# Expert weights of tokens 0-127 summed in DRAM by indirect DMAs instead of by matmuls of one-hot matrices

### What does this kernel compute?

```python
def peer_ffn(h, w_q, sub_keys, u, v):
    ht = h.reshape(T, D)
    q = (ht @ w_q).reshape(T, PEER_HEADS, 2, PEER_HALF)
    scores = jnp.einsum('thcd,hckd->thck', q, sub_keys)
    s1, i1 = lax.top_k(scores[:, :, 0], PEER_TOPK)
    s2, i2 = lax.top_k(scores[:, :, 1], PEER_TOPK)
    cand_s = (s1[..., :, None] + s2[..., None, :]).reshape(T, PEER_HEADS, PEER_TOPK * PEER_TOPK)
    cand_i = (i1[..., :, None] * PEER_N_KEYS + i2[..., None, :]).reshape(...)
    top_s, pos = lax.top_k(cand_s, PEER_TOPK)
    idx = jnp.take_along_axis(cand_i, pos, axis=-1)
    g = jax.nn.softmax(top_s, axis=-1)
    ...
        act = jax.nn.gelu(jnp.einsum('pd,phkd->phk', hb, u[ib]))
        return jnp.einsum('phk,phkd->pd', g * act, v[ib])
```

### What was edited?

The weights of tokens 128-255 are still made by one-hot matmuls (32 groups per layer in place of 64). Those of tokens 0-127 go through DRAM. GpSimd clears an array of 8 MB per layer (16 DMAs of 512 KB, issued after the sinks of the attention). The top-k, before in one pass over 16 units, now runs in three rounds of 4, 4 and 8 units; the first two rounds are tokens 0-127. After each of these, GpSimd issues 64 indirect DMAs (per head and rank, 128 values of 4 bytes) that add the weights to the cells (expert, token), and waits after each 16. Then it fetches the array in 16 parts of 512 KB into two tiles that lie over `h_hi`, and VectorE multiplies each part into A within stage V, once per eight blocks, the first part before V starts. The softmax's Exp and its table loads come three times a layer instead of once. The free block from which the scratch begins moves from 112 to 114.

```diff
-N_GROUPS = SEQ // 4
+N_GROUPS = P // 4
+ROUND_HEADS = (4, 4, 8)
+N_ROUNDS = len(ROUND_HEADS)
+ROUND_UNIT = [sum(ROUND_HEADS[:r]) for r in range(N_ROUNDS)]
+BUILD_BLOCKS, SOFT_BLOCKS = 2, 2
+ROUND_AT = [6 * ROUND_UNIT[r] + (BUILD_BLOCKS + SOFT_BLOCKS) * r for r in range(N_ROUNDS)]
...
+        spread_w = [nc.dram_tensor(f"spread_w{l}", (P, KEYS, P), F32, kind="Internal").ap() for l in range(DEPTH)]
...
@@ mix_gpsimd
+                if layer == 0:
+                    pool.memset(zeros[:], 0.0).then_inc(zeros_set, 1)
+                    pool.wait_ge(zeros_set, 1)
+                for i in range(16):
+                    pool.dma_start(spread_w[layer][8 * i:8 * i + 8].rearrange("e (a b) t -> (e a) (b t)", a=16).rearrange("p (n f) -> p n f", f=512),
+                                   spread(zeros[:].rearrange("p (n f) -> p n f", n=1), 1, 2)).then_inc(cleared.sem, 16)
 
                 pool.wait_ge(on_sum.sem, on_sum.base + 1)
                 pool.tensor_tensor(orstd, oss, halfpow[:, 0:16], ALU.pow).then_inc(on_pow.sem, 1)
...
+            spread_tile = [h_hi[:, 4 * i:4 * i + 4, :].rearrange("p c s -> p (c s)").bitcast(F32).rearrange("p (k t) -> p k t", t=P) for i in range(2)]
+
+            def peer_gpsimd(pool, layer):
+
+                cells = spread_w[layer].rearrange("a b (t o) -> (a b t) o", o=1)
+                pool.wait_ge(cleared.sem, cleared.base)
+                for h in range(PEER_HEADS):
+                    if h in ROUND_UNIT:
+                        pool.wait_ge(mass_done.sem, mass_done.base + ROUND_UNIT.index(h) + 1)
+                    if h:
+                        pool.wait_ge(scattered.sem, scattered.base + 16 * TOPK * h)
+                    for r in range(TOPK):
+                        pool.indirect_dma_start(cells, bass.IndirectOffsetOnAxis(ap=cell_at[:, h, r:r + 1], axis=0), mass[:, h, r:r + 1], None,
+                                                compute_op=ALU.add).then_inc(scattered.sem, 16)
+                pool.wait_ge(scattered.sem, scattered.base + 16 * P)
+                pool.wait_ge(up_read.sem, up_read.base + 2 + B_V)
+
+                def fetch(i):
+                    pool.dma_start(spread_tile[i % 2], spread_w[layer][:, 8 * i:8 * i + 8, :]).then_inc(spread_in[i % 2].sem, 16)
+                fetch(0)
+                fetch(1)
+                for i in range(2, 16):
+                    pool.wait_ge(spread_done.sem, spread_done.base + i - 1)
+                    fetch(i)
...
@@ peer_scalar
-                act.activation(sel_s, sel_s, ACT.Exp).then_inc(soft_out.sem, 1)
-                table_of(act, ch, ACT.Gelu_apprx_tanh)
+                    table_of(act, ch, ACT.Exp)
+                    split_hi(act, B_U + end + 2, (B_U + end + 2) % 4)
+                    act.wait_ge(soft_in.sem, soft_in.base + r + 1)
+                    act.activation(sel_s[:, 0:heads, :], sel_s[:, 0:heads, :], ACT.Exp).then_inc(soft_out.sem, 1)
+                    table_of(act, ch, ACT.Gelu_apprx_tanh)
...
+                act.wait_ge(spread_done.sem, spread_done.base + 1)
                 act.wait_ge(g_read.sem, g_read.base + N_GROUPS)
                 part_hi(act, src, 0, 0)
...
+                with act.Fori(0, 15) as n:
+                    for i in range(8):
+                        if i == 7:
+                            act.wait_ge(spread_done.sem, n + (spread_done.base + 2))
+                        ahead(n * 8 + i, n * 8 + (B_V + i), i % 4, n, i)
...
@@ peer_vector
+                def masses(r):
+
+                    if r >= 0:
+                        soft_weights(r, best_f[:, 0:ROUND_HEADS[r]], mass[:, ROUND_UNIT[r]:ROUND_UNIT[r + 1], :]).then_inc(mass_done.sem, 1)
+                for r in range(N_ROUNDS):
+                    best_lists(r, lambda: masses(r - 1))
+                    candidates(r)
+                    best_candidates(r)
...
                 def weigh(g, s):
                     dve.wait_ge(g_done.sem, g_done.base + g + 3)
-                    a = A[:, :, bass.ds(g * 4, 4)]
+                    a = A[:, :, bass.ds(g * 4 + P, 4)]
...
+                def spread_product(i, n, turn):
+
+                    there, part_a = spread_in[i], A[:, bass.ds(n * 16 + 8 * turn, 8), 0:P]
+                    dve.wait_ge(there.sem, n * 16 + (there.base + 16 * (turn // 2 + 1)))
+                    dve.tensor_tensor(part_a, part_a, spread_tile[i], ALU.mult).then_inc(spread_done.sem, 1)
+                spread_product(0, 0, 0)
                 part_lo(dve, src, 0, 0)
...
-                blocks_loop(dve, B_V, N_V - 1, ahead_v)
+                with dve.Fori(0, 7) as n:
+                    for i in range(16):
+                        if i in (3, 11):
+                            spread_product(1 - i // 8, n, 1 + i // 8)
+                        ahead_v(n * 16 + i, n * 16 + (B_V + i), i % 4, n, i)
```

More of the change, by code:

```diff
@@ L66 @@
 V_MIXG, V_CONVW, V_CONVB, V_BX, V_BA, V_APAR, V_BGATE, V_FFNG, V_SUBLN, N_VEC = 0, 8, 40, 48, 56, 64, 72, 96, 104, 105
-C_ID, C_IOTA, N_CST = 0, 128, 256
+C_ID, C_IOTA, C_ROW, N_CST = 0, 128, 256, 257
 N_REL = 384
@@ L176, in trunk @@
         halfpow = sb(top, "halfpow", [P, 16])
+        zeros = sb(top, "zeros", [P, 512])
         bank = [top.enter_context(nc.psum_tensor(f"bank{i}", [P, 512], F32)) for i in range(8)]
@@ L212, in trunk @@
         sc_done, sc_read = flag("sc_done", 0, 8), flag("sc_read", 0, 8)
-        lists_in, lists_top, lists_out = flag("lists_in", 0, 16), flag("lists_top", 0, 16), flag("lists_out", 0, 2)
-        cand_done, cand_in, cand_top = flag("cand_done", 0, 1), flag("cand_in", 0, TT * PEER_HEADS + 1), flag("cand_top", 0, TT * PEER_HEADS)
-        soft_in, soft_out, routed = flag("soft_in", 0, 1), flag("soft_out", 0, 1), flag("routed", 0, 1)
+        lists_in, lists_top, lists_out = flag("lists_in", 0, 16), flag("lists_top", 0, 16), flag("lists_out", 0, 2 * N_ROUNDS)
+        cand_done, cand_in, cand_top = flag("cand_done", 0, N_ROUNDS), flag("cand_in", 0, TT * PEER_HEADS + N_ROUNDS), flag("cand_top", 0, TT * PEER_HEADS)
+        soft_in, soft_out, routed = flag("soft_in", 0, N_ROUNDS), flag("soft_out", 0, N_ROUNDS), flag("routed", 0, 1)
+        zeros_set, cleared = sem("zeros_set"), flag("cleared", 16 * 16)
+        mass_done, scattered = flag("mass_done", 0, N_ROUNDS - 1), flag("scattered", 0, 16 * P)
+        spread_in = [flag(f"spread_in{i}", 0, 8 * 16) for i in range(2)]
+        spread_done = flag("spread_done", 0, 16)
         rt_done, picks_in = flag("rt_done", 0, 3), flag("picks_in", 0, 1)
@@ L1132, in trunk @@
             picks = sb(part, "picks", [P, 3, TT, P])
-            picks_t = sb(part, "picks_t", [P, 4, SEQ])
+            picks_t = sb(part, "picks_t", [P, 4, P])
+            mass = sb(part, "mass", [P, PEER_HEADS, TOPK])
+            cell_at = sb(part, "cell_at", [P, PEER_HEADS, TOPK], U32)
             hot = sb(part, "hot", [P, 2, 2, 4, P])
@@ L1137, in trunk @@
             best_f = sb(part, "best_f", [P, TOPK])
-            whole = sb(part, "whole", [P, TT, P], I32)
+            whole = sb(part, "whole", [P, P], I32)
             diag_peer = picks[:, 0, :, :]
@@ L1144, in trunk @@
             BY_ACT = (2, 2)
-            FREE = 112
+            FREE = 114
             keys_t = A[:, 88:96, :].rearrange("p a (b k) -> p (a b) k", b=2)
@@ L1148, in trunk @@
             q_t = A[:, 112:128, :]
-            flat = A[:, 112:128, :].rearrange("p a b -> p (a b)")
-            UNITS = TT * PEER_HEADS
+            flat = A[:, FREE:KEYS, :].rearrange("p a b -> p (a b)")
+            UNITS = PEER_HEADS
             spot = [0]
@@ L1206, in peer_scalar, with lists_from_top, stage_lists @@
                     act.activation(score[:, 4 * i:4 * i + 4, :].rearrange("p a b -> p (a b)"), bank[2 + i % 6][:, :], ACT.Copy).then_inc(sc_read.sem, 1)
[L1207 to L1214, removed]
+                def lists_from_top(r, u):
+                    s = u % 2
+                    act.wait_ge(lists_top.sem, lists_top.base + ROUND_UNIT[r] + u + 1)
+                    act.activation(s16[:, 2 * u:2 * u + 2, :], best[:, s, :, :], ACT.Copy)
+                    return act.activation(i16[:, 2 * u:2 * u + 2, :], best_at[:, s, :, :], ACT.Copy)
+                def stage_lists(r, u):
+                    g = ROUND_UNIT[r] + u
+                    act.activation(lists[:, u % 2, :, :], score[:, 2 * g:2 * g + 2, :], ACT.Copy).then_inc(lists_in.sem, 1)
                 act.wait_ge(sc_read.sem, sc_read.base + 8)
                 stage_lists(0, 0)
-                stage_lists(1, 1)
+                stage_lists(0, 1)
                 table_of(act, ch, ACT.Gelu_apprx_tanh)
@@ L1225, in plain @@
                     blocks_loop(act, B_U + first, count, lambda k, blk, ring, n, i: (split_hi(act, blk + 1, (ring + 1) % 4), read_gelu(k + first, ring)))
[L1226 to L1234, removed]
-                        read_gelu(k, ring)
@@ L1236, in peer_scalar @@
[L1236 to L1253, removed]
@@ L1262, in peer_scalar @@
-                plain(101, FREE - 101)
```

(196 more changed lines are left out.)

15 lines of the change are left out of this document (removed).

### What did one profiled run look like?

One profiled execution on the slowest core, in us unless ns is written; L12 is line 12 of the kernel. 1 busy time (PEld: TensorE's weight loads), 2 busy tenths in 40 slices (PEclk: granted clock), 3 DMA queues, 4 the chain that ended last, 5 costly groups with the idle time before them and its releaser, 6 DMA issues.

```text
span 2582.5 us, 53628 instructions
## 1 busy us (share of the span) xinstructions
PE 2428.9 (94%) x16770; PEld 2237.4 (87%) x16770; DVE 1764.3 (68%) x4132; ACT 1558.0 (60%) x3530; POOL 31.1 (1%) x96
## 2 busy tenths in 40 slices
PE   8998999999999679999999999999999986899998
PEld 8997889999999568888899988899999985688887
DVE  5666764877765986666656667648777659766666
ACT  5567745655555865555555677455555558655555
POOL 0000100000000000000000001000000000000000
PEclk9999999999999999999999999999999999999999
DMA  6554444455554015555544443545555440255554
GB/s 216 190 180 131 133 161 169 163 183 185 184 172 153 0 68 193 194 195 195 194 153 168 168 147 121 174 147 180 186 187 179 167 142 0 96 190 190 191 194 170
DMA packets 116446, 413.66 MB, mean 160 GB/s; under 512 B 8028, under 2 KB 18196, under 8 KB 116116
## 3 DMA queue, kind: packets, MB, share of 16 engines
q1 hardware_dynamic: 115860, 412.44, 46.6%
q10 hardware_dynamic: 512, 0.29, 0.0%
HBM read 411.09 MB, written 4.23 MB: 161 GB/s over the span
## 4 chain that ended last, share of the span: by engine, by line
PE 83%; DVE 9%; ACT 4%; issue 3%; DVEq 1%; DMA 0%; ACTq 0%; POOL 0%; POOLq 0%
PE bank L282 16%; PE bank L284 16%; PE bank L283 16%; PE bank L297 10%; PE bank L298 9%; PE bank L299 9%; DVE hot L1427 3%; DVE w_lo L264 1%; DVE hot L1431 1%; ACT w_hi L251 1%; DVE A L1437 1%; PE bank L374 1%; ACT L324 1%; PE bank L1047 1%; DVEq L1431 1%
## 5 line engine op out<-in xcount | busy, mean ns | idle before, releaser
L264 DVE TENSOR_TENSOR w_lo<-raw,w_hi 128x512 fp32r<-128x512 f32 x1512 | 1028.1, 689 | 744.8 <-ACT w_hi L251 731.8
L251 ACT ACTIVATE w_hi<-raw 128x512 fp32r<-128x512 f32 x1512 | 905.3, 626 | 376.0 <-PE bank L299 310.6
L282 PE MATMUL bank<-h_hi,w_hi 128*128 128x256 f32 x3360 | 963.5, 287 | 14.1 <-DVE w_lo L264 14.0
L283 PE MATMUL bank<-h_lo,w_hi 128*128 128x256 f32 x3360 | 953.8, 284 | 0.0
L284 PE MATMUL bank<-h_hi,w_lo 128*128 128x256 f32 x3360 | 953.7, 284 | 0.0
L282 PEld LDWEIGHTS bank<-h_hi,w_hi 128*128 128x128 f32 x3360 | 647.2, 193 | 23.4 <-DVE w_lo L264 16.6
L283 PEld LDWEIGHTS bank<-h_lo,w_hi 128*128 128x128 f32 x3360 | 647.7, 193 | 0.5
L284 PEld LDWEIGHTS bank<-h_hi,w_lo 128*128 128x128 f32 x3360 | 647.5, 193 | 0.0
L297 PE MATMUL bank<-w_hi,a_hi 128*128 128x512 f32 x1088 | 425.4, 391 | 8.3 <-issue 5.0
L298 PE MATMUL bank<-w_lo,a_hi 128*128 128x512 f32 x1088 | 424.8, 390 | 0.0
L299 PE MATMUL bank<-w_hi,a_lo 128*128 128x512 f32 x1088 | 424.5, 390 | 0.0
(11 more groups left out here) (186 smaller groups left out, 1980.6 us busy)
## 6 DMA issues: line engine op xcount, KB each, us to landing
raw<-stream SPq DMA_DIRECT2D x378, 1024.0 KB, 4.9
hank<-rel_hankel SPq DMA_DIRECT2D x16, 256.0 KB, 2.7
rel_hankel<-rel_line SPq DMA_DIRECT2D x16, 192.0 KB
hank<-rel_hankel SPq DMA_DIRECT2D x16, 128.0 KB, 2.1
A<-subkeys SPq DMA_DIRECT2D x2, 1024.0 KB, 5.0
x<-x_in SPq DMA_DIRECT2D x2, 512.0 KB, 4.2
pr<-lru_w SPq DMA_DIRECT2D x2, 512.0 KB, 8.2
out<-x SPq DMA_DIRECT2D x4, 256.0 KB, 2.0
```

The lines of the kernel that those rows point to most:

```text
L251: act.activation(w_hi[:, (ring % 2) * 2 + k, :], raw[:, slot, sub, 512 * k:512 * k + 512], ACT.Copy).then_inc(w_hi_done, 1)
L264: dve.tensor_tensor(w_lo[:, q, :], raw[:, slot, sub, 512 * k:512 * k + 512], w_hi[:, q, :].bitcast(F32), ALU.subtract).then_inc(w_parts, 1)
L282: pe.matmul(ps, hi, rhs_hi(4 * k + c), start=first, stop=False)
L283: pe.matmul(ps, hi, rhs_lo(4 * k + c), start=False, stop=False)
```

### What were the times without the change?

| | us |
|---|---|
| time, median of 3 runs | 2584.67 (2582.19 to 2586.2) |
| the profiled execution's own time | 2584.68 |
| its span | 2582.5 |
| PE busy | 2428.9 (94%) |
| DVE busy | 1764.3 (68%) |
| ACT busy | 1558.0 (60%) |
| POOL busy | 31.1 (1%) |
| share of the chain that ended last | PE 83%, DVE 9%, ACT 4%, issue 3% |
| DMA | 413.66 MB, mean 160 GB/s |

### What was expected?

The prediction took TensorE to bound U and V, VectorE the stage "weights"; 110 us saved, against 38 us of costs partly hidden, gave net about -78 us: 2506 us, range 2475 to 2575.

### Did it help?

The kernel now needs 4.0% less time.

The kernel after takes 2480.18 us (median of 4 runs, 2474.34 to 2482.44) against 2585.24 us for the kernel before (4 runs beside it): a ratio of 0.9595, 95% interval 0.9583 to 0.9606. The profiled executions have spans of 2480.6 and 2582.5 us, 101.9 us apart.

A forecast was written before the change was run, and what follows sets the result against it.

The forecast's parts named there:

- The stage's price: Stage "weights", paced by VectorE: a group costs 1.71 us; thirty-two fewer take 55 us off each layer, 110 us in all.
- The condition: Scatter before V: weights ready about 540 and 620 us, array complete about 880, leaving 2.6 us per indirect DMA; should fit.
- bad outcome: Scatter at 4 us per indirect DMA ends 180 us late each layer, TensorE waits before V: about 2830 us; slower overall 0.19.
- the sum of what comes back: Costs of the new path: about 19 us a layer, 38 in all, some expected hidden; net about -78 us.
- The first product before V: Just before V: VectorE's product of the first part, 1024 elements, stands on the path and takes at most 1.4 us.
- The other fifteen products: Within V, where VectorE idles 129 of 348 us: each delays a split about as long as the ring's lead, 5 us a layer.
- The two further Exp rounds: In the top-k rounds: two more Exp rounds cost some 3 us each, by the table load on the chain.
- The clear: Ahead of the power that releases the normalisation at 318.86, competing with the stream: 7 us a layer allowed.

### Why was the prediction right, and where its sum was off?

The main cause of the gain is the halved stage "weights". In the kernel before, VectorE set the pace there with 1.71 us a group, no DMA ran, and V could not start until the last group was done. Halving the groups alone, in the kernel before, took it from 2583.89 to 2475.36 us, 108.5 us; giving the changed kernel all its groups back cost 112.8 us. The forecast had 110 us, from the same 1.71 us times 64 groups. The whole change took 105 us off (2585.24 to 2480.18 us), so the rest of it took little back. The forecast had counted on more, and the measured time lies only 5 us above the lower end of its range of 2475 to 2575 us.

**The stage's price held.** It was read where it counts: in a stretch that one engine paces (VectorE, busy 109.30 of 112 us), from the rhythm of the chain of waits, not from the instructions' busy time. In the kernel after the rhythm is the same 3.42 us for two groups.

**The condition held, with room.** The forecast said that 128 indirect DMAs a layer had to stay below 2.6 us each, took a plain transfer's 2.1 us as the nearest row, and expected them to fit because sixteen go out without a wait. They took 2.23 us each. But the price is not the landing, and that 2.23 lies so near 2.1 is chance: within a sixteen the pace is GpSimd's issue, mostly 1.54 us and a gap of 0.30 us, and a landing adds about 3 us after each sixteenth. The forecast's bad outcome was a DMA of 4 us, a scatter that ends 180 us too late, and 2830 us. By its own dates that scatter ends 172 us too late (540 + 128 x 4 = 1052 against 880), and its 2830 us leaves out the costs that come back. The outcome itself is real and lies one wait away: with a wait after each indirect DMA the same 128 took 540 us, 4.2 us each, TensorE waited some 208 us before V in each layer, and the kernel took 2888.7 us. Nor is the room large: with the scatter begun after eight units in place of four, 69 us later, the last landing came after the last group was done, V started 15.4 us later in the first layer, and the kernel took 2510.09 us.

The Trainium skill ("DMA: Bandwidth & Descriptors", section "Anatomy of one DMA — SWDGE (gpsimd) path") puts the fixed cost of a DMA issued by GpSimd at about 2.0 us and most of that into completion, with descriptor generation "small, variable". For these DMAs of 128 single values the traces differ on both: from the start of the issue to landing took 3.0 us with no other transfer running and 5.5 us beside the stream, and GpSimd's issue was 1.54 us of it, about half of the 3.0, and set the pace.

**The step that was off is the sum of what comes back.** The forecast allowed 38 us for both layers, took some of it as hidden, and came out at a net gain of 78 us, which leaves 32 us of costs; the net gain was 105 us. In a kernel with all 64 groups, the clear, scatter, rounds and products cost 9.1 us in all (2592.95 against 2583.89 us), and beside the halved groups 4.8 us (2480.18 against 2475.36 us). Term by term:

- The first product before V: at most 1.4 us a layer forecast, 1.15 us measured. Right.
- The other fifteen products: 5 us a layer forecast, nothing measured. TensorE has no wait for VectorE within V; a product of 1.22 us fits into the lead that the split weights have. From V's first matmul to the sum after it the first layer took 349.73 against 348.76 us and the second 346.50 against 346.45 us. The first layer's microsecond is TensorE's clock: at V's start 11 matmuls came 0.43 us apart in the kernel after and 6 in the kernel before, until the step fell to 0.23 us.
- The two further Exp rounds: 6 us a layer forecast, nothing measured. This term was read from a table load on the chain of waits, 1.28 us before and again behind the Exp. But the changed code splits a weight block between the two loads. TensorE's waits for the split at these places, columns: who waited for whom, us in total, times, longest; first the kernel before at its one Exp (742 to 756 us):

```profile
PE bank L282 <- DVE w_lo L264: 2.6, 1, 2.6
```

Then the kernel after at its three, 530 to 545 us, 612 to 626 us (the first row is that of both) and 764 to 775 us:

```profile
PE bank L295 <- DVE w_lo L277: 0.5, 1, 0.5
...
PE bank L295 <- DVE w_lo L277: 0.6, 1, 0.6
```

  Three rounds cost 0.5 + 0.5 + 0.6 = 1.6 us in place of 2.6. The forecast priced the new rounds by the old arrangement of the same instructions. That the split between the loads is the reason is read from the traces; no kernel had it put back.
- The clear: 7 us a layer forecast, about 2 us in the first layer and 0.7 us in the second by the two traces. Set side by side step by step, VectorE in the kernel after was already 0.5 us behind the kernel before when the clear began, and 2.7 us behind at 345 us; in the second layer, counted from its start, 1.5 and then 2.2 us. The clear does disturb the stream: a load of weights that lands in 4.9 us at this place in the kernel before stands on the chain with 10.30 us (8.55 us in the second layer). But GpSimd had issued all 16 DMAs before the sum that it waits for anyway, so the power was not late.

GpSimd in the kernel after, the clear and the power behind it (start, duration, engine, line, operation, tiles, count, and in brackets the idle time before it and what ended it):

```profile
296.50 11.62 POOL L584 DMA_DIRECT2D spread_w<-zeros  x16 [0.31 <-POOL zeros L581]
309.78 3.31 POOL L588 TENSOR_TENSOR small<-small,halfpow 128x16 f32<-128x16 f32 x1 [1.66 <-DVE small L976]
```

The chain of waits behind it, first one row of the kernel before, then two of the kernel after, whose last is the same step (start, duration, what):

```profile
342.47 0.70 DVE o_lo L916
...
319.71 10.30 DMA raw<-stream
...
345.21 0.70 DVE o_lo L936
```

The mixers' differences, 1.1 us in the first layer and 4.2 us in the second, are for the rest mostly TensorE's clock, which fell at different places in the two traces. Just behind the clear the kernel before ran at a mean granted clock of 0.70 of full speed, between the two levels of 0.50 and 1.00, from 343.4 to 349 us, and the kernel after at 1.00 from 345.8 to 351 us; that gave the kernel after 1.6 us back. In the second layer it lost 1.4 us at the start, where the same 32 matmuls took 5.47 us in place of 4.07, and 1.6 us near 1608 us. First the kernel before, then the kernel after:

```profile
1293.30 4.07 PE bank L374 x32
...
1241.76 5.47 PE bank L387 x32
```

With all 64 groups put back they took 5.47 us here as well, with the groups halved alone 4.07 us, but in that kernel 5.46 us behind the second layer's mixers. So the lower clock comes without the change too; whether the change makes it likelier at this place stays open. No kernel with the rest of the change but without the clear was run, so the clear's share stays read from the traces.

### What carries over to other kernels?

A stage in which one engine sets the pace and the next one waits for it is worth what its instructions take, in full, if half of its work can be made elsewhere before it starts; its price can be read from the rhythm of the chain of waits. The length of work moved to an idle engine does not lie on the path as long as it ends before its result is wanted, so work out that date, and the start that it forces: here GpSimd's 285 us fitted only because the first round was over early, and only because the DMAs were in flight together. Costs that come back in stages bound by another engine should be priced by that engine's wait in the new arrangement, not by the moved instructions' own length.

### What did the runs show of the hardware?

- An indirect DMA of 128 single values that adds into DRAM costs GpSimd 1.54 us at least (1.67 us in the mean of 256) and a gap of 0.30 us; a plain DMA of 512 KB cost it 0.54 us (the fetch) or 11.62 / 16 = 0.73 us (the clear).
- The landing of such an indirect DMA, counted from the start of its issue, took 3.0 us with no other transfer and 5.5 us beside the stream of weights (180 GB/s).
- The start of V shows TensorE's granted clock at either of its two levels, 1.2 GHz (0.50 of full speed) and 2.4 GHz (1.00), or a mean between them where it changes. The columns are those of the earlier trace rows; the rows are the kernel after, the kernel before, and the kernel before with its groups halved:

```profile
888.00:893.00 5.00, 4.46 (x11) 3.49 (x12) 2.75 (x5) 2.01 (x5) 0.41 (x1) 0.50 0.66 207
...
941.00:946.00 5.00, 4.92 (x15) 3.97 (x16) 2.35 (x5) 1.81 (x5) 0.00 (x0) 0.66 0.42 148
...
886.00:891.00 5.00, 4.58 (x20) 3.77 (x21) 3.51 (x7) 2.96 (x7) 0.00 (x0) 1.00 0.35 118
```

  In the last of these matmuls were 0.23 us apart at once and not 0.43 at first. TensorE had waited 2.8, 1.7 and 1.7 us before. From the first matmul to the end of V the last took 347.17 us against 348.76 us in the kernel before: 1.6 us that belong to the clock and not to the change. In the second layer of the kernel after, the same wait of 2.8 us left the clock at 1.00, and in that of the kernel with halved groups it was the low level that came first. Why it stayed up at one place and fell at another after waits of the same length stays open; differences of one or two microseconds between such kernels can be the clock alone.
